# A weight quarter and a weight sum moved to spare halves of PSUM banks in a seven-product matrix multiplication

## The diff under test

The scheme's operands move between places and engines; what is computed stays. ScalarE copies weight quarter 21 of each unit (`copy_21`) to the upper 256 columns of two PSUM banks, and VectorE reads it from there for s1 and s3. The sum s2 is written to the upper halves of two other banks instead of SBUF; its high part (ScalarE), its low part (now VectorE, `part_s2_low`) and the sum s4 read it there. The low part of product 22 moves from VectorE to GpSimd. The order of the sums becomes s1, s2, s3, s4, the first matmul of a unit also waits for s3, GpSimd waits for s2 before it starts the low part of s1, the next load waits for all three low parts that read the raw unit or its sum, and three pieces of other VectorE work (`g_rest`) move two units later.

```diff
-SUMS = ("s1", "s2", "s4", "s3")
+LO_PARTS = ("11", "s1", "12", "s3", "s4")
+SUMS = ("s1", "s2", "s3", "s4")
...
+        def psum_21(w):
+            return banks[:, 1024 * (2 * (w % 2) if w else 3):][:, 0:1024].rearrange("p (i n) -> p i n", i=2)[:, :, 256:512]
+        def psum_s2(w):
+            return banks[:, 1024 * (2 * (w % 2) + 1):][:, 0:1024].rearrange("p (i n) -> p i n", i=2)[:, :, 256:512]
...
 # SyncE, before the load of unit w + 2
-                        sp.wait_ge(piece_lo.sem, piece_lo.at(l, nth(PARTS, w, "12")))
+                        sp.wait_ge(piece_lo.sem, piece_lo.at(l, nth(LO_PARTS, w, "12")))
                         sp.wait_ge(part_22_lo.sem, part_22_lo.at(l, w + 1))
+                        sp.wait_ge(part_s2_lo.sem, part_s2_lo.at(l, w + 1))
...
 # GpSimd
-                    if part in ("s1", "s2"):
-                        pool.wait_ge(part_summed.sem, part_summed.at(l, nth(SUMS, w, part) + 1))
+                    if part == "s1":
+                        pool.wait_ge(part_summed.sem, part_summed.at(l, nth(SUMS, w, "s2")))
                     inc(pool.tensor_tensor(lo, src, hi.bitcast(F32), ALU.subtract), piece_lo)
+                def part_22_low(w):
+                    pool.wait_ge(part_22_hi.sem, part_22_hi.at(l, w + 1))
+                    inc(pool.tensor_tensor(part_of(w_lo, w, "22"), quarter(U_SEVEN + w, 1, 1), part_of(w_hi, w, "22").bitcast(F32), ALU.subtract), part_22_lo)
...
                         for w in range(SEVENS):
-                            for part in PARTS:
+                            part_low(w, "11")
+                            if w:
+                                part_22_low(w - 1)
+                            for part in LO_PARTS[1:]:
                                 part_low(w, part)
+                        part_22_low(SEVENS - 1)
...
 # ScalarE
+                    if part == "s2":
+                        ins = act.activation(by_halves(part_of(w_hi, w, part)), k_of(psum_s2(w)), ACT.Copy)
...
+                def copy_21(w):
+                    u = U_SEVEN + w
+                    act.wait_ge(raw_landed[u % RING], landed(l, u))
+                    if w == 0:
+                        act.wait_ge(gT_done.sem, gT_done.at(l, 4))
+                    elif w == 1:
+                        act.wait_ge(gT_done.sem, gT_done.at(l, 6))
+                    else:
+                        done = (conved, gT_done)[w % 2]
+                        act.wait_ge(done.sem, done.at(l, column(w - 2, 0) + 1))
+                    inc(act.activation(k_of(psum_21(w)), by_halves(quarter(u, 0, 1)), ACT.Copy), copied_21)
...
                     if more:
+                        copy_21(w + 1)
                         for part in ("s1", "s2", "12"):
                             part_high(w + 1, part)
...
 # VectorE, part_sum
+                        ins = dve.tensor_tensor(by_halves(dst), by_halves(quarter(u, 1, 0)), k_of(psum_s2(w)), ALU.subtract)
+                    elif part == "s2":
+                        dve.wait_ge(part_summed.sem, part_summed.at(l, nth(SUMS, w, "s1")))
+                        if w >= 2 and w % 2 == 0:
+                            dve.wait_ge(tapped.sem, tapped.at(l, w))
+                        ins = dve.tensor_tensor(k_of(dst), by_halves(s1), by_halves(quarter(u, 0, 0)), ALU.subtract)
                     else:
                         wait_place(dve, l, w, part)
+                        dve.wait_ge(copied_21.sem, copied_21.at(l, w + 1))
+                        other = by_halves(quarter(u, part == "s1", part == "s1"))
+                        ins = dve.tensor_tensor(by_halves(dst), other, k_of(psum_21(w)), ALU.add if part == "s1" else ALU.subtract)
...
-                def part_22_low(w):
-                    dve.wait_ge(part_22_hi.sem, part_22_hi.at(l, w + 1))
-                    inc(dve.tensor_tensor(part_of(w_lo, w, "22"), quarter(U_SEVEN + w, 1, 1), part_of(w_hi, w, "22").bitcast(F32), ALU.subtract), part_22_lo)
+                def part_s2_low(w):
+                    dve.wait_ge(piece_hi.sem, piece_hi.at(l, nth(HI_PARTS, w, "s2")))
+                    inc(dve.tensor_tensor(by_halves(part_of(w_lo, w, "s2")), k_of(psum_s2(w)), by_halves(part_of(w_hi, w, "s2").bitcast(F32)), ALU.subtract), part_s2_lo)
...
 # VectorE, the loop
                 for w in range(SEVENS):
                     if w:
                         make_12(w - 1)
                         columns(w - 1, 0)
+                        if w in (10, 12, 14):
+                            g_rest((w - 10) // 2)
                         make_21(w - 1)
-                    part_22_low(w)
...
                     keep_sixth(w)
                     if w + 1 < SEVENS:
                         part_sum(w + 1, "s1")
-                        part_sum(w + 1, "s2")
                     keep_fifth(w)
                     if w + 1 < SEVENS:
+                        part_sum(w + 1, "s2")
+                        part_sum(w + 1, "s3")
                         part_sum(w + 1, "s4")
+                    else:
+                        columns(w - 1, 1)
                     make_22(w)
                     if w + 1 < SEVENS:
-                        part_sum(w + 1, "s3")
-                    if w:
-                        columns(w - 1, 1)
-                    if w in (8, 10, 12):
-                        g_rest((w - 8) // 2)
+                        part_s2_low(w + 1)
+                        if w:
+                            columns(w - 1, 1)
...
 # TensorE
-                    pe.wait_ge(piece_lo.sem, piece_lo.at(l, nth(PARTS, w, "11")))
+                    pe.wait_ge(piece_lo.sem, piece_lo.at(l, nth(LO_PARTS, w, "11")))
+                    pe.wait_ge(part_summed.sem, part_summed.at(l, nth(SUMS, w, "s3")))
                     product(w, "11", "c11", tokens_of(a_hi, 0, 0), tokens_of(a_lo, 0, 0), True)
...
-                    pe.wait_ge(piece_lo.sem, piece_lo.at(l, nth(PARTS, w, "s2")))
+                    pe.wait_ge(part_s2_lo.sem, part_s2_lo.at(l, w + 1))
                     wait_banks(w, "c21")
                     product(w, "s2", "c21", tok_hi[1], tok_lo[1], True)
```

More of the change, by code:

```diff
@@ L519, in build @@
         piece_hi = signal("piece_hi", 6 * SEVENS)
-        piece_lo = signal("piece_lo", 6 * SEVENS)
+        piece_lo = signal("piece_lo", 5 * SEVENS)
+        part_s2_lo = signal("part_s2_lo", SEVENS)
+        copied_21 = signal("copied_21", SEVENS)
         part_22_hi = signal("part_22_hi", SEVENS)
@@ L635, in wait_place, with by_halves, k_of @@
                 wait_spent(eng, l, *part_at(old))
+        def psum_21(w):
+            return banks[:, 1024 * (2 * (w % 2) if w else 3):][:, 0:1024].rearrange("p (i n) -> p i n", i=2)[:, :, 256:512]
+        def psum_s2(w):
+            return banks[:, 1024 * (2 * (w % 2) + 1):][:, 0:1024].rearrange("p (i n) -> p i n", i=2)[:, :, 256:512]
+        def by_halves(part):
+            return part.rearrange("p (i k) n -> p i k n", i=2)
+        def k_of(v):
+            return v.rearrange("p i (k n) -> p i k n", n=P)
         def column(w, b):
@@ L1435, in part_high @@
                     wait_place(act, l, w, part)
-                    ins = act.activation(part_of(w_hi, w, part), src, ACT.Copy)
+                    if part == "s2":
+                        ins = act.activation(by_halves(part_of(w_hi, w, part)), k_of(psum_s2(w)), ACT.Copy)
+                    else:
+                        ins = act.activation(part_of(w_hi, w, part), src, ACT.Copy)
                     inc(ins, part_22_hi if part == "22" else piece_hi)
@@ L1461, in _ @@
                 cast_to(U_UP + 6)
+                copy_21(0)
                 for part in HI_PARTS[:4]:
@@ L1971, in part_sum @@
                     u = U_SEVEN + w
-                    dst = s4_sum[:] if part == "s4" else part_of(w_sum, w, part)
-                    s1, s2 = (part_of(w_sum, w, p) for p in ("s1", "s2"))
+                    dst = {"s2": psum_s2(w), "s4": s4_sum[:]}[part] if part in ("s2", "s4") else part_of(w_sum, w, part)
+                    s1 = part_of(w_sum, w, "s1")
                     if part == "s4":
                         if w:
-                            dve.wait_ge(piece_lo.sem, piece_lo.at(l, nth(PARTS, w - 1, "s4")))
+                            dve.wait_ge(piece_lo.sem, piece_lo.at(l, nth(LO_PARTS, w - 1, "s4")))
+                        dve.wait_ge(piece_hi.sem, piece_hi.at(l, nth(HI_PARTS, w, "s2")))
[5 more added lines that the diff above has]
+                        ins = dve.tensor_tensor(k_of(dst), by_halves(s1), by_halves(quarter(u, 0, 0)), ALU.subtract)
@@ L2043, in _ @@
                 conv_taps(4)
-                for part in SUMS[:3]:
-                    part_sum(0, part)
+                part_sum(0, "s1")
+                part_sum(0, "s2")
                 conv_taps(5)
                 part_sum(0, "s3")
+                part_sum(0, "s4")
+                part_s2_low(0)
                 gate(4)
@@ L2737, in _ @@
                         pe.wait_ge(tok_lo_made.sem, tok_lo_made.at(l, 2))
```

(10 more changed lines are left out.)

## What the kernel has to compute

```python
def conv_ffn(h, w_up, conv_w, conv_b, w_down):
    u = h @ w_up
    a, b = u[..., :D_FF], u[..., D_FF:]
    a = lax.conv_general_dilated(a, conv_w[:, None, :].astype(a.dtype), window_strides=(1,),
                                 padding=[(CONV_WIDTH - 1, 0)], dimension_numbers=('NWC', 'WIO', 'NWC'),
                                 feature_group_count=D_FF) + conv_b
    return (jax.nn.gelu(a) * b) @ w_down
```

## The kernel as it stood

| | before |
|---|---|
| median of 3 runs | 1687.38 us |
| the profiled execution's own time | 1687.56 us |
| its span in the profile | 1685.8 us |
| PE (TensorE matmul) busy | 1653.9 us, 98% |
| DVE (VectorE) busy | 919.9 us, 55% |
| ACT (ScalarE) busy | 829.5 us, 49% |
| POOL (GpSimd) busy | 1002.8 us, 59% |
| granted TensorE clock, mean | 0.998 of full speed |
| chain that ended last, by engine | PE 76%, DVE 15%, issue 5%, ACT 2%, POOL 1% |

### Profiler output for the unedited kernel

How to read it: one execution, slowest core, us unless ns; L and a number is a source line. 1 busy time by engine, 2 the same in 40 slices (tenths; PEclk the granted TensorE clock), 3 DMA queues, 4 the chain that set the end, 5 groups by cost and what they waited for, 6 DMA issues and landing times.

```text
span 1685.8 us, 26921 instructions
## 1 busy us (share of the span) xinstructions
PE 1653.9 (98%) x10369; PEld 1404.9 (83%) x10369; DVE 919.9 (55%) x1733; ACT 829.5 (49%) x1618; POOL 1002.8 (59%) x689
## 2 busy tenths in 40 slices
PE   9999999999999999999999999999999999999998
PEld 7888776888898998978888886768888989998886
DVE  3454665253287999811333456653442879998113
ACT  6326776364363555532353367764543535555222
POOL 4447667463447787855633567655534568876552
PEclk9999999999999999999999999999999999999999
DMA  6234111242222332233323340122413223322321
GB/s 226 76 99 132 51 26 52 88 138 75 75 87 77 101 101 88 87 127 100 113 89 100 99 132 26 27 63 75 163 51 113 76 75 100 101 77 75 128 97 75
DMA packets 101210, 154.39 MB, mean 92 GB/s; under 512 B 4396, under 2 KB 76380, under 8 KB 101084
## 3 DMA queue, kind: packets, MB, share of 16 engines
q1 hardware_dynamic: 98572, 147.16, 27.0%
q10 hardware_dynamic: 2512, 5.51, 0.9%
HBM read 150.56 MB, written 2.10 MB: 91 GB/s over the span
## 4 chain that ended last, share of the span: by engine, by line
PE 76%; DVE 15%; issue 5%; ACT 2%; POOL 1%; DVEq 0%; ACTq 0%; POOLq 0%
PE banks L2113 21%; PE banks L2115 20%; PE banks L2114 20%; PE banks L2428 4%; PE banks L2481 4%; PE banks L2457 4%; DVE w_sum L1989 3%; DVE w_sum L1984 2%; DVE w_sum L1981 2%; DVE conv L1945 1%; DVE w_lo L1995 1%; PE banks L2241 1%; PE banks L2157 1%; DVE banks L2012 1%; DVE banks L2023 1%
## 5 line engine op out<-in xcount | busy, mean ns | idle before, releaser
L918 POOL TENSOR_TENSOR w_lo<-raw,w_hi 128x1024 fp32r<-128x1024 f32 (+2 forms) x198 | 486.2, 2474 | 424.1 <-ACT w_hi L1106 411.4
L1106 ACT ACTIVATE w_hi<-raw 128x1024 fp32r<-128x1024 f32 (+2 forms) x200 | 195.4, 1019 | 331.0 <-PE banks L2115 323.3
L2113 PE MATMUL banks<-w_hi,a_lo 128*128 128x512 f32 (+1 forms) x864 | 332.5, 385 | 0.1
L2115 PE MATMUL banks<-w_hi,a_hi 128*128 128x512 f32 (+1 forms) x864 | 330.1, 382 | 0.0
L2114 PE MATMUL banks<-w_lo,a_hi 128*128 128x512 f32 (+1 forms) x864 | 330.0, 382 | 0.0
L2113 PE MATMUL banks<-a_hi,w_lo 128*128 128x256 f32 (+1 forms) x768 | 247.4, 322 | 6.1 <-DVE keep L2006 5.4
L2115 PE MATMUL banks<-a_hi,w_hi 128*128 128x256 f32 (+1 forms) x768 | 244.4, 318 | 0.0
L2114 PE MATMUL banks<-a_lo,w_hi 128*128 128x256 f32 (+1 forms) x768 | 244.4, 318 | 0.0
L2113 PEld LDWEIGHTS banks<-w_hi,a_lo 128*128 128x128 f32 x864 | 162.3, 188 | 32.8 <-issue 1.7
L2115 PEld LDWEIGHTS banks<-w_hi,a_hi 128*128 128x128 f32 x864 | 162.2, 188 | 31.3
L2114 PEld LDWEIGHTS banks<-w_lo,a_hi 128*128 128x128 f32 x864 | 162.3, 188 | 30.6
(11 more groups left out here) (319 smaller groups left out, 3521.2 us busy)
## 6 DMA issues: line engine op xcount, KB each, us to landing
raw<-in_ffn_w_up SPq DMA_DIRECT2D x44, 1024.0 KB, 5.1
raw<-in_ffn_w_down SPq DMA_DIRECT2D x20, 1024.0 KB, 5.0
raw<-in_w_in SPq DMA_DIRECT2D x19, 1024.0 KB, 5.1
raw<-in_x_wk SPq DMA_DIRECT2D x8, 1024.0 KB, 5.2
raw<-in_x_wv SPq DMA_DIRECT2D x8, 1024.0 KB, 4.8
raw<-in_x_wq SPq DMA_DIRECT2D x8, 1024.0 KB, 5.2
raw<-in_x_wo SPq DMA_DIRECT2D x8, 1024.0 KB, 5.0
raw<-in_cmp_wk SPq DMA_DIRECT2D x4, 1024.0 KB, 5.2
```

Source lines behind the costliest of these rows:

```text
L918: inc(pool.tensor_tensor(lo_half(u, half), raw_half(u, half), hi_half(u, half).bitcast(F32), ALU.subtract), lo_made, n)
L1106: inc(act.activation(hi_half(u, half), raw_half(u, half), ACT.Copy), hi_made)
L2113: pe.matmul(dst, st_lo, mv_hi, start=first, stop=False, skip_group_check=shared)
L2115: return pe.matmul(dst, st_hi, mv_hi, start=False, stop=last, skip_group_check=shared)
```

## Measured

New time over old: 0.9825, so faster.

The changed kernel takes 1657.64 us (median of 4 runs, 1657.58 to 1657.72) where the kernel before took 1686.7 us beside it: a ratio of 0.9825, 95% interval 0.9808 to 0.9842. The profiled execution took 1657.59 us, with a span of 1655.9 us, 29.9 us less than the span before.

What follows compares the result with a forecast made beforehand. It took TensorE as the limit of the seven-product stage, with VectorE setting the pace before the change; some 18 of 21 us of lost TensorE time would return, giving 1669 us, range 1662 to 1682.

Steps and rivals of the forecast that it cites:

- That TensorE would run without gaps and VectorE would drop below it: Seven-product stage: VectorE does 2.0 us less a unit, about 8 us, under TensorE's 10.1; TensorE has few gaps.
- The size of the loss in the stage: Seven-product stage: TensorE loses a mean 1.8 us in 30, over about 175 us a layer and two layers 21 us.
- the stage's end: End of the seven-product stage, before the down projection: the forecast named no loss or gain there.
- the gain kept back: Seven-product stage: of 21 us lost by TensorE, some 18 were expected back, allowing for a few gaps.
- The feared costs: Stage's units: VectorE behind ScalarE's copy, GpSimd's later low half delaying loads; 0.8 us a unit, 1713 us; slower: chance 0.08.

## Afterwards

### Why the direction was right and the size too small

**The main cause.** VectorE was the pacemaker of the seven-product stage, mostly because of where its operands lay. A 128 x 512 sum with both operands in SBUF took 0.68 us while GpSimd stood still and for the most part 1.44 to 1.73 us beside a GpSimd operation; the same shape with one operand in PSUM took 0.68 us beside GpSimd too. With the change, VectorE went from 93.2 to 73.7 us busy between 570 and 670 us, TensorE lost its gaps, and the stage's body (the seven products of all 16 units, without the pause at the end) fell from 168.6 to 156.85 us in each of two layers. That is 23.4 of the 29.9 us. Putting one quarter in PSUM and changing nothing else of the old kernel took it from 1688.4 to 1668.2 us, which is 9.4 of the 11.7 us a layer. Putting all operands back in SBUF in the changed kernel, with its new order and division of the work, lost 7.2 of the 11.7 us a layer again, at 1672.4 us; the other 4.5 us didn't depend on the place.

**That TensorE would run without gaps and VectorE would drop below it: right.** The forecast had VectorE at about 8 us a unit; it is 73.7 us in 100, or 7.4 us in a unit of 10.08 us. The sums s1 and s3 and the low half landed at the 0.68 us read from the old kernel's group with a PSUM operand. What the forecast left out is the sum s2, which fell from 1.39 to 0.74 us though it reads two SBUF operands as before; only its result went to PSUM. GpSimd's wait moved: in the old kernel it waited for s4's sum (L1987), and in the changed kernel it waits for s2's (L2030), as the profile's pages before and after have it (the low part of s1 is among the first group's operations and among the second's):

```profile
L1000 POOL TENSOR_TENSOR w_lo<-w_sum,w_hi 128x512 fp32r<-128x512 f32 x96 | 140.4, 1477 | 66.5 <-DVE s_sum L1987 66.5
```

```profile
L1020 POOL TENSOR_TENSOR w_lo<-w_sum,w_hi 128x512 fp32r<-128x512 f32 x64 | 83.0, 1296 | 56.5 <-DVE banks L2030 40.9
```

So 30 of the 32 sums s2 now start while GpSimd stands still and take 0.69 to 0.70 us; the other two took 1.38 us. Even with s2 back in SBUF and the quarter in PSUM its sum took 0.73 us on average. For this sum it mattered when GpSimd ran, and not where the result lay.

**The size of the loss in the stage: under-counted by 2 us, then cut by 3 us for no reason in the rows.** The forecast set 250 matmuls, what fits in 30 us at one every 0.12 us, against 241 and 229, had a mean loss of 1.8 us, 21 us in all, and kept 3 back for gaps that might stay. The 250 was right and is what the changed kernel starts. But 241 and 229 also count the two or three matmuls that had started before the stretch; only 238 and 227 start in it. With 12 and 23 missing at 0.12 us each, the mean loss is 2.1 us in 30, and over the body of 168.6 us in two layers 23.6 us, near the 23.4 us measured. No gap was left.

**The step that failed most: the stage's end wasn't in the sum.** The sum took only the loss inside the stage. The diff also moves the taps of the last unit ahead of an operation that waits for TensorE. Before, these taps, the gelu behind them, the copy of the first down weights on ScalarE and their low part on GpSimd came late one after the other, and TensorE paused for 2.0 us at the end of the stage and for another 0.5 us shortly behind. The old kernel with this move alone took 1681.1 us against 1688.4 us, and the changed kernel with the move undone 1664.4 us against 1657.6 us. By the traces the pauses are 5.0 us of the gain (1.9 + 0.6 us in each of two layers). It is this step that put the result below the forecast's low end of 1662 us: the changed kernel without the move, at 1664.4 us, lies inside the range. The trace before had a sign of it, TensorE busy for 18.0 of the 20 us in which the pause lies:

```profile
720.00:740.00 20.00, 17.99 (x79) 14.11 (x78) 4.46 (x5) 9.55 (x12) 15.02 (x8) 1.00 0.46 158
```

Of the roughly 11.4 us between the 1669 us forecast and the 1657.6 us measured, the pauses are 5.0 us, the gain kept back 3 us, the under-counted loss 2.4 us, and the clock of the next paragraph 1.1 us.

**A drop of the clock that went with the pause: 1.1 us.** In the old kernel's profiled execution TensorE paused for 2.0 us at the end of the second layer's stage and the granted clock was then 0.65 and 0.66 of full in two stretches from 1557 to 1562 us, that is, in part at 1.2 GHz in place of 2.4; matmuls of 512 columns started 0.43 us apart instead of 0.23. The first down products took 23.83 us there and 22.76 us in the first layer, where the clock stayed up. In the changed kernel the clock didn't fall in either.

```profile
1557.00:1559.00 2.00, 1.57 (x4) 1.05 (x5) 0.09 (x1) 1.99 (x3) 1.56 (x2) 0.65 0.00 0
1559.00:1562.00 3.00, 3.00 (x10) 2.34 (x10) 1.13 (x1) 0.91 (x2) 2.53 (x2) 0.66 0.71 232
```

**The feared costs: none of them came.** The forecast feared that VectorE would be held up by ScalarE's copy and the next weight load by the low half of the seventh product, now late on GpSimd; at 0.8 us more a unit that would have been 1713 us. VectorE waited 0.2 us for ScalarE's copy in the whole stage of a layer, and whatever the load lost did not reach TensorE, which waited for nothing in the stage.

**What the parts are worth.** They don't add up, since VectorE only has to be faster than TensorE. With all operands in SBUF but the new order and division, the kernel took 1672.4 us: it keeps 4.5 us a layer of the gain in the stage's body, and goes without the pause at the stage's end. With only the copied quarter taken out of the changed kernel it took 1657.8 us, and with only s2 back in SBUF 1657.8 us; at 24.9 and 24.2 us busy in 30, VectorE has room in both. Whether it was the order of the sums with GpSimd's moved wait, the later `g_rest` pieces (other VectorE work) or the low half of the seventh product on GpSimd that gave the 4.5 us a layer wasn't tried.

### What to carry to other kernels

Before a sum is shortened, read the same line's durations beside a busy and beside an idle GpSimd; where they differ by two, give one operand a place in PSUM, or let the sum run while GpSimd waits anyway; here either took such a sum to 0.7 us. Once the pacemaker is below the limit, further relief of it buys nothing, so take one part at a time. And look at the end of a stage by itself: the last item of a loop can leave behind a wait what the next stage's first operand needs, and moving it costs one line.

### What the hardware showed

**Here VectorE with two SBUF operands waited for GpSimd, and with one in PSUM it didn't.** From the timeline of the kernel before:

```profile
634.85 1.75 POOL L1000 TENSOR_TENSOR w_lo<-s_sum,w_hi 128x512 fp32r<-128x512 f32 x1
635.70 1.44 DVE L1981 TENSOR_TENSOR w_sum<-raw 128x512 f32<-128x512 f32 x1
636.55 1.75 POOL L1000 TENSOR_TENSOR w_lo<-raw,w_hi 128x512 fp32r<-128x512 f32 x1
637.25 1.61 DVE L1984 TENSOR_TENSOR w_sum<-w_sum,raw 128x512 f32<-128x512 f32 x1
```

The sum that starts at 635.70 us ends at 637.14, and GpSimd's operation beside it ends at 636.60; the next pair ends at 638.86 and 638.30. Both sums end 0.55 us behind GpSimd's operation, whatever their start, which fits waiting for it and then running for most of the usual 0.68 us, and doesn't fit two engines at half speed. It is so in the whole trace: of the 160 operations of this shape that read two SBUF operands (the four sums and the low half of 16 units in both layers), 108 start while a GpSimd operation runs, and every one of them ends 0.55 us behind it; the other 52 take 0.67 to 0.70 us. GpSimd loses as well: its operation takes 1.75 us there and 1.30 us undisturbed. In all 15 sums s1 of the first layer's stage the duration is 0.68 us with no GpSimd operation beside them, or 1.44 to 1.45 us with one all the way. The Trainium skill (SBUF — State Buffer, section "Who interferes with whom") has a rule that bears on this: a VectorE instruction with two SBUF inputs contends with a GpSimd instruction that reads SBUF, one with at most one SBUF input doesn't, and the shared pair of ports is an exclusive lock. By that rule s1 should be short after the change, and the trace agrees, with 0.68 us beside a GpSimd operation that runs throughout. It agrees on s2's sum too, which has its result in PSUM and both inputs in SBUF: where it met a running GpSimd operation it took 1.38 us.

**A pause of TensorE doesn't always cost clock.** Pauses of 2.0 us at the same place were followed by a lower granted clock in the second layer of one profiled execution and by none in the first layer, nor in either layer of the changed kernel with the taps put back or of the old kernel with the quarter in PSUM, whose starts show the same 2.03 to 2.05 us.
